# Weighted values between output pieces: one attention's tiles are multiplied earlier or later, and an output product starts with the passes whose operands are ready

## The chip, the cores and the metric

The kernel runs on one core of one Trainium2 chip. A core has five engines with an instruction list each: TensorE (matmuls, into the eight PSUM banks), VectorE, ScalarE, GpSimd and SyncE (here only the queue that issues DMAs). They run their lists in order and meet by semaphores. The metric is the device time of one execution in microseconds, as the median of the runs.

## The reference

One pass over 256 tokens of width 1024, in fp32, through two blocks: an even layer (a sliding-window attention beside a state-space mixer), an odd layer (a stick-breaking attention), each with a gated feed-forward layer; then a second block with a linear attention, a block-sparse attention, an attention over a memory, and a mixture of 32 experts. The change is in the output product of three attentions:

```python
# even layer
o_attn = swa_sink_attention(q, k, v, sinks[i])
o_ssm = s5_mixer(u, ...)
mixed = jnp.concatenate([o_attn, o_ssm], axis=-1) @ even_w_out[i]
# odd layer
mixed = stick_breaking_attention(q, k, v) @ odd_w_out[i]
# memory attention of the second block
o = jnp.einsum('bhqk,bkhd->bqhd', p, v).reshape(B, S, MEM_W)
return o @ w_co
```

Each attention has 8 heads of 64 (the memory attention 4 of 128): probabilities times values per head give the rows that the output matrix is multiplied with.

## The kernel before

Weights stream from HBM as pieces of 128 x 2048 fp32 (1 MB) into a ring of six slabs. SyncE loads a piece when the piece six places ahead in the stream has been used (`load`; the semaphore `piece_used` is TensorE's). Most products are made in three passes: each operand is split into a rounded part (`hi`, type fp32r) and the rest (`lo`), and `three_passes` (L1463 to L1465) adds hi x hi, hi x lo and lo x hi. The split of a weight piece is two steps: ScalarE rounds it (`piece_hi_part`, L892) into one of four further slabs, VectorE subtracts the rounded part from the piece, in place (`piece_lo_part`, L2275). The order of all these steps on each engine is written out by hand: the program of an engine is one long list, and a step that waits holds up all that stands behind it there.

An attention's tail goes as follows. `turn_probs` transposes each head's probabilities into a PSUM bank (L1612); VectorE copies the even heads out (`pt_even`, L2195), ScalarE the odd ones (`pt_odd`, L850). `weighted_values` (L1625, L1626) multiplies the values with them: a tile of four heads per bank, so two tiles, 0 and 1. A tile is new input of the output product, so it is split too: ScalarE rounds it into `MT_hi` (`out_hi_part`, L855), VectorE subtracts (`out_lo_part`, L2203). `output_part_split` then multiplies each output piece, which takes two of the eight row groups, for two blocks of 128 tokens and two halves of the 1024 columns: 8 products, 24 passes. The four sums lie in PSUM banks 4 to 7. `add_residual` (VectorE, L2215) adds them to X, `norm` (TensorE, L1330) transposes X for the next layer, and the feed-forward product begins.

The banks of all other results rotate: `TILE_PLAN` lists every result tile in the order in which TensorE opens it, tile n uses bank n mod 4, and opening it waits until the tile four places ahead has been copied out (`emptied`). So the plan must follow the program's order.

The three places:

- A, even layer: `even_out_b` has two pieces (the state-space rows), the first in plain fp32 (`output_part`, L1391), the second split; `even_out_a` has two (the attention's rows), both split (`even_hi_part`, L1044, and `even_lo_part`, L2560). The first four splits of the feed-forward layer, `ffn0` 0 to 3, use the slabs that hold this attention's scores and probabilities, so they stand behind its last step on ScalarE and VectorE.
- B, second half (`sb1`) of the odd layer's attention: `odd_out` has four pieces, two for each half of the heads.
- C, memory attention: `c_out` has two pieces.

The experts' weights follow; their loads start when the places they go to come free.

Of the kernel before, what the change touches and what calls it, by code (L numbers as in the profile page):

```python
# [101 lines left out]
def attention_tiles(name):  # L102
# [8 lines left out]
             + [("glu", ["a"] * 2), ("swa_pt", VA * 4), ("swa_o", ["v"] * 2), ("norm1", ["v"] * 4), ("norm2", ["v"] * 4), ("odd_q0", ["v"] * 2), ("odd_k0", ["v"] * 2), ("sb0_s", ["v"] * 8), ("odd_v0", VA),  # L111
                ("odd_q1", ["v"] * 2), ("odd_k1", ["v"] * 2), ("sb0_pt", VA * 4), ("sb0_o", ["v"] * 2), ("sb1_s", ["v"] * 8), ("odd_v1", VA),
                ("sb1_pt", VA * 4), ("sb1_o", ["v"] * 2)]
# [57 lines left out]
def build(nc, a, out):  # L171
    with ExitStack() as ctx:
# [643 lines left out]
        def _(act):  # L816
# [253 lines left out]
            for half in range(2):  # L1070
# [27 lines left out]
                pt_odd(name, A1, 384)  # L1098
                for i in range(2):
                    out_hi_part(name + "_o", i, 4 * half + 2 * i)  # L1100
# [187 lines left out]
        def _(pe):  # L1288
# [93 lines left out]
            def output_part(name, pieces, first, opening, closing):  # L1382


                for n, i in enumerate(pieces, first):
                    w = piece(FIRST_PIECE[name] + i, 2)
                    for tb in range(2):
# [10 lines left out]
                    if n != closing:  # L1398
                        ins.then_inc(piece_used, 1)
# [10 lines left out]
            def output_part_split(name, pieces, first, opening, closing, hi, lo, ready=None, tiles=None):  # L1410

                for n, i in enumerate(pieces, first):
                    if tiles is not None:
                        wait_emptied(pe, tiles, n - first)
# [3 lines left out]
                    for tb in range(2):  # L1418
                        t = slice(tb * P, (tb + 1) * P)
                        for half in range(2):  # L1420
                            c = slice(half * 512, (half + 1) * 512)
                            for kk in range(2):
                                kt = 2 * n + kk
                                ins = three_passes(ps[:, 4 + 2 * tb + half, :], (hi[:, kt, t], lo(kt)[:, t]),
                                                   (wh[:, kk, c], wl[:, kk, c]), n == opening and kk == 0, n == closing and kk == 1)
                                if kk == 0:
                                    pay_piece(ins)
                            if n == closing:
                                ins.then_inc(mix_full, 1)
                    if n != closing:  # L1430
                        ins.then_inc(piece_used, 1)
# [185 lines left out]
            def weighted_values(name, PT, v):  # L1617

                for t in range(2):
# [159 lines left out]
            wait_all_emptied(pe, "swa_o")  # L1779
            output_part_split("even_out_a", range(2), 0, 2, 1, MT_hi, even_lo_of)  # L1780
# [6 lines left out]
            for half in range(2):  # L1787
# [9 lines left out]
                if half == 0:  # L1797
                    feature_major_split("odd_q1", 2)
                    feature_major_split("odd_k1", 2)
                else:  # L1800
                    output_part_split("odd_out", range(2), 0, 0, 3, MT_hi, odd_lo_of)
                for part in range(2):
                    turn_probs(name, S1, (sb_expd, 2 * half + part + 1), range(4 * part, 4 * part + 4))
                wait_all_emptied(pe, f"odd_v{half}")
                weighted_values(name, A1, lambda h, kb: ov[:, kb, 512 * half + 64 * h:512 * half + 64 * h + 64])
# [1230 lines left out]
```

## Time and profile before

| what | value |
|---|---|
| runs | 1298.68, 1296.28, 1294.86 us, median 1296.28 |
| profiled execution | 1295.68 us, span 1293.9 us |
| mean granted TensorE clock | 0.942 |
| busy: TensorE, VectorE, ScalarE | 1132.7 us (88%), 691.6 us (53%), 464.2 us (36%) |
| moved by DMA | 343.54 MB, mean 266 GB/s |

The span runs from the first to the last instruction of the profiled execution; its own time is 1.8 us longer. The page cuts the span into 40 slices of 32.3 us. TensorE is nearly always busy in the first 28, and the DMA engines from the 26th on. A timeline row is one instruction or several of the same line in a row, with the idle time ahead of it and what ended that. One fp32 product shows as two records.

### The profile page before, as it was taken

The page shows a single profiled execution, that of the slowest core. Times are in us where ns is not written, and L with a number is a line of the kernel's source. Part 1 is how long each engine was busy: PE and PEld are TensorE (multiplying, and loading weights), DVE is VectorE, ACT ScalarE, POOL GpSimd, SP SyncE. Part 2 cuts the span into 40 slices and gives each one's busy share as a digit, 9 for nine tenths or more (in the row PEclk, how much of TensorE's full clock was granted, in tenths as well). Part 3 has the DMA queues.
Part 4 walks back from the last instruction along what each step waited for, and adds up shares of the span by engine and source line. Part 5 has one row for each costly group of instructions (what it writes and reads, how often), then busy time and mean ns, then how long its engine had stood idle before and what let it go on. Part 6 is the DMA issues. An engine that isn't in the chain of part 4 may idle for free.

```text
span 1293.9 us, 18701 instructions
## 1 busy us (share of the span) xinstructions
PE 1132.7 (88%) x7750; PEld 872.5 (67%) x7750; DVE 691.6 (53%) x980; ACT 464.2 (36%) x618; POOL 47.5 (4%) x102
## 2 busy tenths in 40 slices
PE   8999999999999999999999999998747556656665
PEld 8978888889998988888998999963213122222221
DVE  7976777788788787778477677642011010101022
ACT  5674433334766443335455545431001010101011
POOL 6410000000000000000000000001000000000000
PEclk9999999999999999999999999999778787888788
DMA  8334555554434365556653566899999999999996
GB/s 266 133 106 137 183 195 195 195 194 163 163 131 145 120 215 180 188 196 210 220 164 100 195 229 234 315 426 430 431 430 431 431 431 431 432 431 432 430 426 257
DMA packets 130046, 343.54 MB, mean 266 GB/s; under 512 B 10754, under 2 KB 100036, under 8 KB 115636
## 3 DMA queue, kind: packets, MB, share of 16 engines
q1 hardware_dynamic: 128188, 337.88, 68.4%
q0 software_dynamic: 1536, 4.33, 1.1%
q8 instruction: 54, 0.88, 0.3%
q10 hardware_dynamic: 248, 0.28, 0.1%
q14 instruction: 20, 0.16, 0.0%
HBM read 341.41 MB, written 2.62 MB: 266 GB/s over the span
## 4 chain that ended last, share of the span: by engine, by line
PE 70%; DMA 21%; DVE 3%; ACT 2%; SPq 2%; issue 1%; ACTq 0%; DVEq 0%
PE ps L1561 12%; PE ps L1463 10%; PE ps L1465 10%; PE ps L1464 10%; DMA ring<-in_w_exp_down_dram 8%; DMA ring<-in_w_exp_up_dram 7%; DMA ring<-in_w_exp_gate_dram 6%; PE ps L2059 6%; PE ps L1563 6%; PE ps L2089 3%; PE ps L1360 1%; PE ps L1375 1%; SPq L642 1%; PE ps L1330 1%; PE ps L1488 1%
## 5 line engine op out<-in xcount | busy, mean ns | idle before, releaser
L2275 DVE TENSOR_TENSOR piece_lo<-ring,piece_hi 128x2048 fp32r<-128x2048 f32 x118 | 266.7, 2284 | 26.2 <-ACT piece_hi L892 25.8
L892 ACT ACTIVATE piece_hi<-ring 128x2048 fp32r<-128x2048 f32 x118 | 223.4, 1914 | 141.5 <-PE ps L1465 80.2
L2059 PE MATMUL ps<-ring,arena 128*32 128x512 f32 x768 | 140.7, 710 | 101.1 <-DMA arena<-in_w_exp_up_dram 31.7
L1561 PE MATMUL ps<-HT_both,piece_hi 128*128 128x512 f32 x640 | 226.9, 399 | 0.0
L1563 PE MATMUL ps<-HT_both,piece_lo 128*128 128x256 f32 x640 | 179.7, 281 | 0.0
L2059 PEld LDWEIGHTS ps<-ring,arena 128*32 128x32 f32 x768 | 37.2, 128 | 195.9 <-issue 195.3
L1561 PEld LDWEIGHTS ps<-HT_both,piece_hi 128*128 128x128 f32 x640 | 120.3, 188 | 29.7
L1563 PEld LDWEIGHTS ps<-HT_both,piece_lo 128*128 128x128 f32 x640 | 120.9, 189 | 0.7
L1463 PE MATMUL ps<-HT_both,piece_hi 128*128 128x256 f32 x368 | 105.0, 285 | 0.0
L1464 PE MATMUL ps<-HT_both,piece_hi 128*128 128x256 f32 x368 | 104.1, 283 | 0.0
L1465 PE MATMUL ps<-HT_both,piece_lo 128*128 128x256 f32 x368 | 104.1, 283 | 0.0
L2089 PE MATMUL ps<-ring,arena 128*32 128x512 f32 x320 | 60.1, 740 | 39.3 <-DMA ring<-in_w_exp_down_dram 21.7
L2962 DVE SCALAR_TENSOR_TENSOR arena<-ps,sm,arena 128x512 f32<-128x512 f32 x8 | 6.0, 750 | 125.9 <-PE ps L2059 125.9
L2965 DVE COPY arena<-ps 128x512 f32<-128x512 f32 x8 | 5.5, 690 | 123.5 <-PE ps L2089 123.5
L1463 PEld LDWEIGHTS ps<-HT_both,piece_hi 128*128 128x128 f32 x368 | 70.6, 192 | 1.3 <-issue 1.2
L1464 PEld LDWEIGHTS ps<-HT_both,piece_hi 128*128 128x128 f32 x368 | 70.6, 192 | 0.0
L1465 PEld LDWEIGHTS ps<-HT_both,piece_lo 128*128 128x128 f32 x368 | 70.6, 192 | 0.0
L1463 PE MATMUL ps<-piece_hi,HB_hi 128*128 128x512 f32 x176 | 69.3, 394 | 0.0
L1465 PE MATMUL ps<-piece_hi,HB_lo 128*128 128x512 f32 x176 | 68.9, 391 | 0.0
L1464 PE MATMUL ps<-piece_lo,HB_hi 128*128 128x512 f32 x176 | 68.6, 390 | 0.0
L2089 PEld LDWEIGHTS ps<-ring,arena 128*32 128x32 f32 x320 | 16.3, 133 | 77.3 <-issue 77.3
L2059 PE MATMUL ps<-arena 128*32 128x512 f32 x232 | 67.1, 725 | 0.0
(496 smaller groups left out, 2085.9 us busy)
## 6 DMA issues: line engine op xcount, KB each, us to landing
ring<-in_w_exp_gate_dram SPq DMA_DIRECT2D x22, 2048.0 KB, 18.8
ring<-in_w_exp_up_dram SPq DMA_DIRECT2D x18, 2048.0 KB, 19.7
ring<-in_w_exp_down_dram SPq DMA_DIRECT2D x18, 2048.0 KB, 19.4
ring<-in_ffn_w_gate_dram SPq DMA_DIRECT2D x22, 1024.0 KB, 5.1
ring<-in_ffn_w_up_dram SPq DMA_DIRECT2D x22, 1024.0 KB, 5.2
ring<-in_ffn_w_down_dram SPq DMA_DIRECT2D x22, 1024.0 KB, 7.0
ring<-in_w_in_dram SPq DMA_DIRECT2D x20, 1024.0 KB, 5.2
ring<-in_odd_w_in_dram SPq DMA_DIRECT2D x12, 1024.0 KB, 5.0
```

The source lines that it names most:

```text
L642: sp.dma_start(pairs[side][e].rearrange("p (k c) -> p k c", k=src.shape[1]), src)\
L892: act.activation(piece_hi[:, h % HI_SLABS, :], ring[:, k % RING, :], ACT.Copy).then_inc(hi_made, 1)
L1330: ins = pe.transpose(banks[kt // 2][:, c:c + P], (X if raw else XN)[:, tb, kt * P:(kt + 1) * P], ident[:, :])
L1360: ins = pe.matmul(b[:, f * T:(f + 1) * T], w[:, kt, (2 * half + f) * P:(2 * half + f + 1) * P], src[:, kt, :], start=(kt == 0), stop=(kt = ...
L1463: pe.matmul(out, sh, mh, start=start, stop=False, skip_group_check=True)
L1464: pe.matmul(out, sh, ml, start=False, stop=False, skip_group_check=True)
L1465: return pe.matmul(out, sl, mh, start=False, stop=stop, skip_group_check=True)
L1561: pe.matmul(b, hi[:, kt, c], HT_both[:, :, kt * T:(kt + 1) * T], start=kt == 0, stop=False, skip_group_check=True)
L1563: ins = pe.matmul(b[:, 1, :], lo[:, kt, c], HT_hi[:, kt, :], start=False, stop=kt == KT - 1, skip_group_check=True)
L2059: ins = pe.matmul(ps[own, 2 + up, :], mGT[:, kt, own], w[e][:, k4 if team0 or halves else kt, :], start=(kt == 0), stop=(kt == KT - 1))
L2089: ins = pe.matmul(ps[own, 4 + c, :], mHT[:, 2 * half + f, own], w[e][:, f, c * 512:(c + 1) * 512], start=(half == f == 0), stop=(half == f ...
L2275: ve.tensor_tensor(piece_lo[k % RING][:, :], ring[:, k % RING, :], piece_hi[:, h % HI_SLABS, :].bitcast(F32), ALU.subtract).then_inc(split, 1)
```

## The change

Three changes of order, and of the waits that go with it.

A: the first `even_out_b` piece is multiplied for token block 0, then tile 0 of the weighted values, then token block 1; the other transposes; the second `even_out_b` piece; then tile 1; then `even_out_a`. B: piece 0 and block 0 of piece 1, transposes of heads 0 to 3, block 1 of piece 1, tile 0, transposes of heads 4 to 6, block 0 of piece 2, the last transpose, tile 1, block 1 of piece 2, piece 3. C: the order on TensorE stays, ScalarE rounds tile 0 of the weighted values ahead of the second `c_out` piece.

In all three, a piece whose rows are new weighted values starts (in token block 0) with the two passes on the rounded part, all four products of the block, after a wait for ScalarE alone; then it waits for VectorE's subtraction and makes the four passes on the rest. The tile plan follows, and ScalarE and VectorE take their steps in the new order.

```diff
-             + [("glu", ["a"] * 2), ("swa_pt", VA * 4), ("swa_o", ["v"] * 2),
+             + [("glu", ["a"] * 2), ("swa_pt", VA * 2), ("swa_o", ["v"]), ("swa_pt", VA * 2), ("swa_o", ["v"]),
...
             even_hi_part(1, "even_out_a", 0)
+            out_hi_part("swa_o", 0, 0)
             even_hi_part(2, "even_out_a", 1)
             pt_odd("swa", PT0, 384, 8, 5)
-            for i in range(2):
+            for i in (1,):
                 out_hi_part("swa_o", i, 2 * i)
...
+                else:
+                    for i in range(2):
+                        pt_odd(name, A1, 384, 4 * i + 4, 4 * i + 1)
+                        out_hi_part(name + "_o", i, 4 + 2 * i)
...
             pt_odd("c", PT3, 512, 4)
+            out_hi_part("c_o", 0, 0)
             piece_hi_part("c_out", 1)
-            for i in range(2):
-                out_hi_part("c_o", i, 2 * i)
+            out_hi_part("c_o", 1, 2)
...
-            def output_part_split(name, pieces, first, opening, closing, hi, lo, ready=None, tiles=None):
+            def output_part_split(name, pieces, first, opening, closing, hi, lo, ready=None, tiles=None, blocks=(0, 1)):
...
                     if tiles is not None:
-                        wait_emptied(pe, tiles, n - first)
+                        pe.wait_ge(out_hi, 2 * SPLIT_TILES.index(tiles) + n % 2 + 1)
...
+                        if tiles is not None and tb == 0:
+                            for half, kk in steps:
+                                pay_piece(pe.matmul(out(half), hi[:, 2 * n + kk, t], wh[:, kk, c(half)], start=opens(kk),
+                                                    stop=False, skip_group_check=True))
+                                pe.matmul(out(half), hi[:, 2 * n + kk, t], wl[:, kk, c(half)], start=False, stop=False,
+                                          skip_group_check=True)
+                            wait_emptied(pe, tiles, n % 2)
+                            for half, kk in steps:
+                                ins = pe.matmul(out(half), lo(2 * n + kk)[:, t], wh[:, kk, c(half)], start=False,
+                                                stop=closes(kk), skip_group_check=True)
...
-            output_part("even_out_b", (0,), 2, 2, 1)
+            output_part("even_out_b", (0,), 2, 2, 1, blocks=(0,))
+            weighted_values("swa", PT0, values, (0,))
+            output_part("even_out_b", (0,), 2, 2, 1, blocks=(1,))
             turn_probs("swa", S0, (swa_probs, 2), range(4, 8))
-            weighted_values("swa", PT0, lambda h, kb: qkv[:, kb, 640 + 64 * (h // 4):704 + 64 * (h // 4)])
             pe.wait_ge(s_mixin, 2)
             even_lo_of = lambda kt: even_lo[:, kt if kt < 4 else kt - 2, :]
             output_part_split("even_out_b", (1,), 3, 2, 1, MT_hi, even_lo_of)
-            wait_all_emptied(pe, "swa_o")
-            output_part_split("even_out_a", range(2), 0, 2, 1, MT_hi, even_lo_of)
+            weighted_values("swa", PT0, values, (1,))
+            output_part_split("even_out_a", range(2), 0, 2, 1, MT_hi, even_lo_of, tiles="swa_o")
...
+                    out_of(0)
+                    out_of(1, blocks=(0,))
+                    turn_probs(name, S1, (sb_expd, 3), range(4))
+                    out_of(1, blocks=(1,))
+                    wait_all_emptied(pe, "odd_v1")
+                    weighted_values(name, A1, values, (0,))
+                    turn_probs(name, S1, (sb_expd, 4), range(4, 7))
+                    out_of(2, "sb1_o", (0,))
+                    turn_probs(name, S1, (sb_expd, 4), (7,))
+                    weighted_values(name, A1, values, (1,))
+                    out_of(2, "sb1_o", (1,))
+                    out_of(3, "sb1_o")
...
+            out_lo_part("swa_o", 0, 0, even_lo[:, 0:2, :])
             even_lo_part(1, "even_out_a", 0)
             pt_even("swa", PT0, 384, 8, 4)
-            for i in range(2):
-                out_lo_part("swa_o", i, 2 * i, even_lo[:, 2 * i:2 * i + 2, :])
             even_lo_part(2, "even_out_a", 1)
+            out_lo_part("swa_o", 1, 2, even_lo[:, 2:4, :])
             for n in range(4):
                 piece_lo_part("ffn0", n)
...
+                else:
+                    for i in range(2):
+                        pt_even(name, A1, 384, 4 * i + 4, 4 * i)
+                        piece_lo_part("odd_out", 2 + i)
+                        out_lo_part(name + "_o", i, 4 + 2 * i, odd_lo[1][:, 2 * i:2 * i + 2, :])
```

ScalarE at place A, before. `even_hi` are the rounded output pieces, `MT_hi<-ps` the rounded tiles of weighted values, `ring<-ps` the copies of probabilities, `piece_hi` the rounded pieces of the feed-forward layer.

```order
L1049 ACTIVATE MT_hi_57<-arena 128x4x128
L1044 ACTIVATE even_hi1_61<-ring 128x2048
L1044 ACTIVATE even_hi2_62<-ring 128x2048
L850 ACTIVATE ring<-ps 128x384 x2
L855 ACTIVATE MT_hi_57<-ps 128x512 x2
L892 ACTIVATE piece_hi_49<-ring 128x2048 x4
L877 ACTIVATE HT_both_56<-ps,cols 128x256 x8
```

And now, on the same engine:

```order
L1049 ACTIVATE MT_hi_57<-arena 128x4x128
L1044 ACTIVATE even_hi1_61<-ring 128x2048
L855 ACTIVATE MT_hi_57<-ps 128x512
L1044 ACTIVATE even_hi2_62<-ring 128x2048
L850 ACTIVATE ring<-ps 128x384 x2
L855 ACTIVATE MT_hi_57<-ps 128x512
L892 ACTIVATE piece_hi_49<-ring 128x2048 x4
L877 ACTIVATE HT_both_56<-ps,cols 128x256 x8
```

Tile 0 has moved up by one output piece and two copies; tile 1 still stands directly ahead of the four roundings of the feed-forward layer.

VectorE at place A, before: `even_lo<-ps` are the tiles' second parts, `piece_lo` with `even_hi` the output pieces' and with `piece_hi` the feed-forward pieces', `X<-X,ps` the residual sums.

```order
L2570 TENSOR_TENSOR even_lo_63<-arena,MT_hi_57 128x4x128
L2560 TENSOR_TENSOR piece_lo2_52<-ring,even_hi1_61 128x2048
L2195 COPY ring<-ps 128x384 x2
L2203 TENSOR_TENSOR even_lo_63<-ps,MT_hi_57 128x512 x2
L2560 TENSOR_TENSOR piece_lo3_53<-ring,even_hi2_62 128x2048
L2275 TENSOR_TENSOR piece_lo4_54<-ring,piece_hi_49 128x2048
L2275 TENSOR_TENSOR piece_lo5_55<-ring,piece_hi_49 128x2048
L2275 TENSOR_TENSOR piece_lo0_50<-ring,piece_hi_49 128x2048
L2275 TENSOR_TENSOR piece_lo1_51<-ring,piece_hi_49 128x2048
L2215 TENSOR_TENSOR X<-X,ps 128x512 x4
```

And now (line numbers are 38 higher):

```order
L2608 TENSOR_TENSOR even_lo_63<-arena,MT_hi_57 128x4x128
L2241 TENSOR_TENSOR even_lo_63<-ps,MT_hi_57 128x512
L2598 TENSOR_TENSOR piece_lo2_52<-ring,even_hi1_61 128x2048
L2233 COPY ring<-ps 128x384 x2
L2598 TENSOR_TENSOR piece_lo3_53<-ring,even_hi2_62 128x2048
L2241 TENSOR_TENSOR even_lo_63<-ps,MT_hi_57 128x512
L2313 TENSOR_TENSOR piece_lo4_54<-ring,piece_hi_49 128x2048
L2313 TENSOR_TENSOR piece_lo5_55<-ring,piece_hi_49 128x2048
L2313 TENSOR_TENSOR piece_lo0_50<-ring,piece_hi_49 128x2048
L2313 TENSOR_TENSOR piece_lo1_51<-ring,piece_hi_49 128x2048
L2253 TENSOR_TENSOR X<-X,ps 128x512 x4
```

Tile 0 has moved ahead of an output piece, tile 1 behind one; the four splits and the residual sums follow tile 1.

VectorE at place B, before (`arena<-ps` are the copies of probabilities, `odd_lo1` the tiles' second parts, `piece_lo3` and `piece_lo4` output pieces 2 and 3, `piece_lo5` and `piece_lo0` the first two of the feed-forward layer):

```order
L2195 COPY arena<-ps 128x384 x4
L2275 TENSOR_TENSOR piece_lo3_53<-ring,piece_hi_49 128x2048
L2203 TENSOR_TENSOR odd_lo1_59<-ps,MT_hi_57 128x512 x2
L2275 TENSOR_TENSOR piece_lo4_54<-ring,piece_hi_49 128x2048
L2275 TENSOR_TENSOR piece_lo5_55<-ring,piece_hi_49 128x2048
L2275 TENSOR_TENSOR piece_lo0_50<-ring,piece_hi_49 128x2048
L2215 TENSOR_TENSOR X<-X,ps 128x512 x4
```

And now:

```order
L2233 COPY arena<-ps 128x384 x2
L2313 TENSOR_TENSOR piece_lo3_53<-ring,piece_hi_49 128x2048
L2241 TENSOR_TENSOR odd_lo1_59<-ps,MT_hi_57 128x512
L2233 COPY arena<-ps 128x384 x2
L2313 TENSOR_TENSOR piece_lo4_54<-ring,piece_hi_49 128x2048
L2241 TENSOR_TENSOR odd_lo1_59<-ps,MT_hi_57 128x512
L2313 TENSOR_TENSOR piece_lo5_55<-ring,piece_hi_49 128x2048
L2313 TENSOR_TENSOR piece_lo0_50<-ring,piece_hi_49 128x2048
L2253 TENSOR_TENSOR X<-X,ps 128x512 x4
```

Tile 1 has moved behind output piece 3; the two feed-forward splits follow it.

## Rows read from the trace of the kernel before

**Rows 1.** The page: busy us of TensorE; DMA busy tenths in 40 slices.
```profile
PE 1132.7 (88%) x7750; PEld 872.5 (67%) x7750; DVE 691.6 (53%) x980; ACT 464.2 (36%) x618; POOL 47.5 (4%) x102
...
DMA  8334555554434365556653566899999999999996
```

**Rows 2.** Busy time by stretch: us, each engine's busy us (count), PEclk, DMA share, GB/s.
```profile
118.00:305.00 187.00, 187.00 (x1021) 160.92 (x1020) 134.68 (x135) 72.06 (x56) 0.00 (x0) 1.00 0.54 185
420.00:604.00 184.00, 184.00 (x995) 158.03 (x995) 137.45 (x135) 73.23 (x52) 0.00 (x0) 1.00 0.53 183
...
834.00:850.00 16.00, 15.69 (x77) 13.00 (x76) 6.91 (x11) 5.98 (x11) 0.85 (x4) 1.00 1.00 420
850.00:862.00 12.00, 9.64 (x83) 8.96 (x81) 8.62 (x49) 6.18 (x14) 0.00 (x0) 1.00 1.01 428
...
902.00:910.00 8.00, 1.29 (x12) 0.23 (x8) 0.75 (x1) 0.69 (x1) 0.00 (x0) 0.81 1.00 430
910.00:914.00 4.00, 4.00 (x24) 1.14 (x20) 0.00 (x0) 0.00 (x0) 0.00 (x0) 0.52 1.02 438
```

**Rows 3.** Timeline of TensorE at place A: start, us, line, tiles, [idle before].
```profile
87.76 7.03 PE L1391 MATMUL ps<-ring,MT 128*128 128x512 f32 x16
94.63 1.47 PE L1612 MATMUL ps<-ident,ring 128*128 128x128 f32 x12
96.33 0.66 PE L1625 MATMUL ps<-ring,arena 128*64 128x256 f32 x4 [0.23 <-DVE ring L2195]
...
99.14 0.50 PE L1463 MATMUL ps<-even_hi,MT_hi 128*128 128x512 f32 x1
...
104.71 0.39 PE L1463 MATMUL ps<-even_hi,MT_hi 128*128 128x512 f32 x1
...
116.19 1.75 PE L1330 MATMUL ps<-ident,X 128*128 128x128 f32 x14 [0.21 <-DVE X L2215]
```

**Rows 4.** Timeline of ScalarE at place A.
```profile
91.07 3.72 ACT L1044 ACTIVATE even_hi<-ring 128x2048 fp32r<-128x2048 f32 x2
...
99.24 0.60 ACT L855 ACTIVATE MT_hi<-ps 128x512 fp32r<-128x512 f32 x1 [0.70 <-PE ps L1626]
99.73 5.51 ACT L892 ACTIVATE piece_hi<-ring 128x2048 fp32r<-128x2048 f32 x3
```

**Rows 5.** Timeline of VectorE at place A.
```profile
102.75 6.69 DVE L2275 TENSOR_TENSOR piece_lo<-ring,piece_hi 128x2048 fp32r<-128x2048 f32 x3
112.04 2.29 DVE L2275 TENSOR_TENSOR piece_lo<-ring,piece_hi 128x2048 fp32r<-128x2048 f32 x1 [2.60 <-ACT piece_hi L892]
114.25 2.47 DVE L2215 TENSOR_TENSOR X<-X,ps 128x512 f32<-128x512 f32 x4
```

**Rows 6.** The chain that ended last, at place A: start, us, what.
```profile
104.90 5.17 DMA ring<-in_ffn_w_up_dram
```

**Rows 7.** Timeline of TensorE at place B.
```profile
399.49 1.47 PE L1612 MATMUL ps<-ident,arena 128*128 128x128 f32 x12
401.53 1.58 PE L1612 MATMUL ps<-ident,arena 128*128 128x128 f32 x12 [0.57 <-ACT arena L1095]
...
406.24 0.50 PE L1463 MATMUL ps<-piece_hi,MT_hi 128*128 128x512 f32 x1 [0.32 <-DVE odd_lo L2203]
...
417.25 0.93 PE L1330 MATMUL ps<-ident,X 128*128 128x128 f32 x7
```

**Rows 8.** Timeline of TensorE at place C.
```profile
837.57 0.50 PE L1463 MATMUL ps<-piece_hi,MT_hi 128*128 128x512 f32 x1 [0.31 <-DVE c_lo L2203]
```

**Rows 9.** Timeline of ScalarE at place B.
```profile
401.38 0.85 ACT L850 ACTIVATE arena<-ps 128x384 f32<-128x384 f32 x2
...
406.45 3.72 ACT L892 ACTIVATE piece_hi<-ring 128x2048 fp32r<-128x2048 f32 x2
```

**Rows 10.** Timeline of VectorE at place B.
```profile
407.26 6.69 DVE L2275 TENSOR_TENSOR piece_lo<-ring,piece_hi 128x2048 fp32r<-128x2048 f32 x3
...
417.45 0.69 DVE L2215 TENSOR_TENSOR X<-X,ps 128x512 f32<-128x512 f32 x1 [0.68 <-PE ps L1465]
```

More of the change, by code:

```diff
@@ L1380, in token_major, with output_part @@
                     owe()
-            def output_part(name, pieces, first, opening, closing):
+            def output_part(name, pieces, first, opening, closing, blocks=(0, 1)):
                 for n, i in enumerate(pieces, first):
                     w = piece(FIRST_PIECE[name] + i, 2)
-                    for tb in range(2):
+                    for tb in blocks:
                         for half in range(2):
@@ L1397, in output_part @@
                                 ins.then_inc(mix_full, 1)
-                    if n != closing:
+                    if n != closing and 1 in blocks:
                         ins.then_inc(piece_used, 1)
@@ L1417, in output_part_split @@
                     wh, wl = even_piece(name, i) if name in EVEN_SPLIT else split_piece(FIRST_PIECE[name] + i, 2)
-                    for tb in range(2):
+                    steps = [(half, kk) for half in range(2) for kk in range(2)]
+                    for tb in blocks:
                         t = slice(tb * P, (tb + 1) * P)
[L1420 to L1428, printed above, removed]
+                        out = lambda half: ps[:, 4 + 2 * tb + half, :]
+                        c = lambda half: slice(half * 512, (half + 1) * 512)
+                        opens = lambda kk: n == opening and kk == 0
+                        closes = lambda kk: n == closing and kk == 1
+                        if tiles is not None and tb == 0:
[8 more added lines that the diff above has]
+                                                stop=closes(kk), skip_group_check=True)
+                                if closes(kk):
+                                    ins.then_inc(mix_full, 1)
+                            continue
+                        for half, kk in steps:
+                            kt = 2 * n + kk
+                            ins = three_passes(out(half), (hi[:, kt, t], lo(kt)[:, t]), (wh[:, kk, c(half)], wl[:, kk, c(half)]),
+                                               opens(kk), closes(kk))
+                            if kk == 0:
+                                pay_piece(ins)
+                            if closes(kk):
@@ L1615, in turn_probs, with weighted_values @@
                     ins.then_inc(bank_full, 1)
-            def weighted_values(name, PT, v):
-                for t in range(2):
+            def weighted_values(name, PT, v, tiles=(0, 1)):
+                for t in tiles:
                     b = open_tile(pe, name + "_o", t)
@@ L1799, in _ @@
                     feature_major_split("odd_k1", 2)
-                else:
[L1801 to L1805, printed above, removed]
-            output_part_split("odd_out", range(2, 4), 2, 0, 3, MT_hi, odd_lo_of, tiles="sb1_o")
+                values = lambda h, kb: ov[:, kb, 512 * half + 64 * h:512 * half + 64 * h + 64]
+                if half == 0:
+                    for part in range(2):
+                        turn_probs(name, S1, (sb_expd, part + 1), range(4 * part, 4 * part + 4))
+                    wait_all_emptied(pe, "odd_v0")
+                    weighted_values(name, A1, values)
+                else:
+                    out_of = lambda i, tiles=None, blocks=(0, 1): output_part_split("odd_out", (i,), i, 0, 3, MT_hi, odd_lo_of,
+                                                                                    tiles=tiles, blocks=blocks)
+                    out_of(0)
[10 more added lines that the diff above has]
+                    out_of(3, "sb1_o")
             norm(3, wait=False, closes="odd_out")
```

24 lines of the change are left out of this document (12 added, 12 removed).

## The prediction

> **What bounds the kernel now.** I read the page's busy shares and its 40 slices first: TensorE is busy 88% of the span, and the DMA engines read 8 in the 26th slice and 9 from the 27th on [rows 1]. So the program has two halves, and the stages that the change touches lie in the first or on the seam. The table by stretch says it more sharply: in the two feed-forward stages (118 to 305 us and 420 to 604 us) TensorE is busy for the whole stretch, at a DMA share of 0.54 and 0.53, while from 834 us the DMA share is 1.00 [rows 2]. What shortens or lengthens the program before 834 us reaches the end in full, since the expert weights start that much earlier or later; what happens behind it on the engines is hidden, as long as the queue does not run dry. Then I read the timeline of each engine at the three places that the diff names.
>
> *Place A* (first attention's output product). TensorE does the plain piece (8 fp32 products, 7.03 us), four transposes, both tiles of weighted values, then three rounded pieces; it stands still for 0.23 us ahead of the weighted values and 0.21 us in the norm transposes, where it waits for VectorE's residual sums [rows 3]. ScalarE rounds the second tile at 99.24 and goes straight on to round weight pieces of the feed-forward layer, three in 5.51 us [rows 4]. VectorE subtracts behind it, three in 6.69 us, then has a gap, a fourth at 112.04, and only then the residual sums, from 114.25 [rows 5]. The chain of waits says why the fourth was late: its DMA was issued at 104.90 and took 5.17 us [rows 6]. So at the end of this place VectorE, not TensorE, is late, by a little.
>
> *Place B* (second half of the stick-breaking attention): pauses of 0.57 us ahead of the last transposes and 0.32 us ahead of the third output piece [rows 7]. *Place C* (memory attention) has one of 0.31 us ahead of the product [rows 8].
>
> **The change part by part.** No arithmetic is added or dropped: the same matmuls, copies and subtractions run, in another order. All the pauses together that it could take away are 0.23+0.21+0.57+0.32+0.31 = 1.64 us. That is the ceiling of the gain on TensorE. What matters is what the new order makes late.
>
> *Place A.* Before, both tiles of weighted values stood ahead of the rounded pieces; now the second stands behind the first rounded piece. TensorE's new sequence, from the same start at 87.76: half the plain piece 3.45 (half of 94.63 − 87.76), tile 0 of the weighted values 1.4 (half of 99.14 − 96.33), the other half 3.45, four transposes 1.5, the first rounded piece 5.5 (104.71 − 99.14 = 5.57, with the start), tile 1 another 1.4 [rows 3]. That ends at 87.76 + 16.7 = 104.5, or 104.7 with the drain of the last product. Nothing in it waits: tile 0's copies follow the transposes that end at the start of this sequence, half a piece earlier, and ScalarE rounds tile 0 between two other roundings (the first of the pair at 91.07 ends at 92.9 [rows 4], when tile 0 is full). TensorE then ends the place near 115.4 instead of 115.6: the pause at the weighted values is gone.
>
> But ScalarE and VectorE run their lists in order. On both, tile 1's step stands ahead of all four splits of the feed-forward pieces. Tile 1 was full near 99.2 (ScalarE took it at 99.24 [rows 4]); it is now full at 104.7, 5.5 us later. ScalarE: 104.7 + 0.6 = 105.3, then pieces at 1.84 each (5.51/3): 107.1, 109.0, 110.8, 112.7. The fourth is no longer late by its DMA: TensorE frees its slot at 103.1, it lands at 108.3 by the 5.17 of [rows 6]. VectorE needs 2.2 per piece (6.69/3 = 2.23 [rows 5]), so it is now the slower: 107.2, 109.4, 111.6, 113.8, end 116.0. The residual sums start at 116.0 instead of 114.25: **1.75 us later**. They take 2.47 for four, and TensorE's norm transposes go on with the third of them: 116.19 before, 117.95 now. TensorE waits some 2.5 us there, with two transposes in between. Since TensorE never waits in 118 to 305 [rows 2], nothing behind gives this back: +1.75. Bounds: if the splits took no longer than the last product, −0.44 (both pauses gone); if each of the four handoffs in the chain (tile full, rounded, split, summed) costs 0.3 more, which is what TensorE's waits for another engine's last step look like here (0.21 to 0.32 [rows 3, 7]), +3.0. I take +1.75, since the chain is made of durations that rows show.
>
> *Place B.* The same rearrangement, finer. The third output piece starts at 406.24 and the norm at 417.25, so a piece is 5.45 (5.5 with the pause) [rows 7], and the first one began two pieces before 399.49, at 388.6. New sequence: one piece and a half to 396.8, four transposes 1.47 to 398.2, the half piece to 401.0; tile 0 waits for ScalarE's copies of heads 1 and 3, which follow the exponential and end at 402.2 [rows 9], so it ends near 402.95; three transposes 1.1 to 404.05; half a piece to 406.8, the last transpose to 407.2, tile 1 to 408.55; half a piece and a piece to 416.75. TensorE gains 0.5 of the 0.89. Here too ScalarE's next roundings stand behind tile 1: before at 406.45 [rows 9], now 408.75 + 0.6 = 409.35. Two pieces: 411.2 and 413.1; VectorE: 411.25, 413.45, end 415.65. Before, its three subtractions from 407.26 ended at 413.9 and the residual sums then ran at TensorE's pace to 418.1 [rows 10]. Now they start at 415.65, and the third, which the norm's third transpose needs, is done at 415.65 + 3 × 0.62 = 417.5; before, that transpose ran at 417.25 + 0.2. The half microsecond of TensorE is given back: 0.0. Bounds −0.5 (VectorE in time) and +1.0 (0.25 more at each of four handoffs).
>
> *Place C.* ScalarE rounds tile 0 ahead of a weight piece instead of behind it, and the product may begin with its two passes on the rounded values: the 0.31 pause [rows 8] goes. The DMA queues are full from 834 us on [rows 2], and the transfer that waits for this attention waits for its second tile of values, which the change does not move. So 0.0 at the end; −0.3 if it counted.
>
> Sum: 1.75 + 0.0 + 0.0. The profiled execution took 1295.68 us (span 1293.9 and 1.8 around it): 1297.4. Its time lies 0.6 below the median of the three runs, 1296.28, and from that the sum is 1298.0. I go half way, from a base of 1296.0, and forecast **1297.7 us**.
>
> **The rivals.** (1) *The pauses decide.* ScalarE's and VectorE's holds lie under TensorE's work and the change gains what it takes away. For it: TensorE is the busy engine, and place B's sums come out close. Against it: in place A VectorE already ended the stage before, and its four splits cannot begin before tile 1. Price: −0.44 − 0.5 − 0.3 at the most, so 1294.8.
>
> (2) *The clock falls at the longer pause.* In place A TensorE stands nearly still for some 2.5 us, where it paused 0.21. If that is enough to bring the granted clock down to its lower level (1.2 of 2.4 GHz), the opening products run at half speed for a time. In 902 to 910 us TensorE is busy 1.29 of 8 us, and the 4 us behind it run at 0.52 of full clock; in 850 to 862 it is idle for 2.4 of 12 us in several pauses and keeps 1.00 [rows 2]. The new pause, in two parts, is nearer to the second row. Price: 4 us of work at half speed is 2 us lost at 0.5 a microsecond; with a second such stretch 4. So 1297.7 + 2 to 4: 1299.7 to 1301.7, slower than before. It decides from the point where 118 us on is granted less than 1.00. The Trainium skill warns of this (TensorE: Matmul & The Clock Gate, section HAM oscillation): waits between bursts of matmuls can re-throttle the array at each of them. By that rule the sum would be the rival's; by the row it stays 1297.7.
>
> (3) *Place B slips too*, by its upper bound, with A at its own: 1296.0 + 3.0 + 1.0 = 1300.0. For it: the chain there has as many handoffs and no slack. Against it: its steps all have rows.
>
> That the order is not what it says is no rival: the rows of the two kernels' lists show the moved steps.
>
> **How the numbers follow.** The forecast's chance is 0.72, (1) 0.12, (2) 0.06, (3) 0.10. Within 0.3% (3.9 us, about what a measurement of this kernel can tell) lie the forecast, nearly all of (1) and most of (3), so no change 0.89; slower is the upper part of (2) and (3) and what I have not seen, 0.08; faster needs more than twice the ceiling of the pauses, 0.03. The range runs from just below rival (1), 1294.6, to just above (3), 1300.8, which also takes in the scatter of the three runs (1294.86 to 1298.68).
>
> **What would show it.** Right: the residual sums at place A start near 116, behind four subtractions in a row without a gap; ScalarE idle from about 98 to 104.7; TensorE waiting for VectorE's residual sums for over 1 us near 117; everything behind shifted by 1.5 to 2 us, the norm of place B included; DMA share 1.00 from about 836. Wrong: tile 1 full before 103, splits that overlap the last product, or a shift at 305 us unlike the one at 118. The forecast fails as a whole if the span changes by more than the shift at 834 us.

## The result, and the profile after

The changed kernel takes 1298.68 us in the median of 13 runs (1297.02 to 1299.89); the kernel before takes 1295.58 in the 13 runs beside them. The ratio is 1.0018, with a 95% interval from 1.0011 to 1.0025: slower, by 1.4 to 3.2 us, which is inside the 0.3% that the prediction calls no change. In a second session (below) the ratio was 1.0022 [1.0013, 1.0031]. The forecast was 1297.7, the range 1294.6 to 1300.8. The profiled execution took 1298.68 us; its span is 1297.0, against 1293.9 before.

The page still has the two halves of [rows 1]; here are TensorE's busy time and the DMA engines' 40 slices.

```profile
PE 1133.8 (87%) x7750; PEld 872.2 (67%) x7750; DVE 690.7 (53%) x980; ACT 464.1 (36%) x618; POOL 47.5 (4%) x102
...
DMA  8323555555434365555653556899999999999996
```

**Place A.** First TensorE's timeline: start, duration, line, tiles, and in brackets the idle time ahead.

```profile
96.58 0.47 PE L1485 MATMUL ps<-even_hi,MT_hi 128*128 128x512 f32 x1
...
102.22 0.66 PE L1647 MATMUL ps<-ring,arena 128*64 128x256 f32 x4
...
115.91 0.41 PE L1336 MATMUL ps<-ident,X 128*128 128x128 f32 x2 [1.01 <-DVE X L2253]
117.01 2.63 PE L1336 MATMUL ps<-ident,X 128*128 128x128 f32 x14 [0.69 <-DVE X L2253]
119.30 0.56 PE L1503 MATMUL ps<-HT_both,piece_hi 128*128 128x256 f32 x1
```

Then ScalarE's two rows and VectorE's three from the same stretch.

```profile
103.83 0.60 ACT L855 ACTIVATE MT_hi<-ps 128x512 fp32r<-128x512 f32 x1 [6.48 <-PE ps L1648]
104.33 7.32 ACT L892 ACTIVATE piece_hi<-ring 128x2048 fp32r<-128x2048 f32 x4
```

```profile
104.53 0.69 DVE L2241 TENSOR_TENSOR even_lo<-ps,MT_hi 128x512 fp32r<-128x512 f32 x1 [5.24 <-ACT MT_hi L855]
106.27 8.90 DVE L2313 TENSOR_TENSOR piece_lo<-ring,piece_hi 128x2048 fp32r<-128x2048 f32 x4 [1.04 <-ACT piece_hi L892]
115.08 2.48 DVE L2253 TENSOR_TENSOR X<-X,ps 128x512 f32<-128x512 f32 x4
```

In this execution the place starts at 86.68 and not at 87.76 as in [rows 3], so times are compared from there. The pause ahead of the weighted values is gone. ScalarE stands 6.48 us until the second tile of weighted values is full and then rounds four pieces in a row; VectorE subtracts four behind it without a gap, and its residual sums start 28.40 us after the place does, where it was 26.49 [rows 3, 5]. TensorE now waits for them 1.01 and 0.69 us.

One thing more shows in the busy time by stretch (us, the busy time of TensorE, weight loads, VectorE, ScalarE and GpSimd with counts, the granted clock, the DMA share, GB/s).

```profile
114.00:115.00 1.00, 0.90 (x4) 0.40 (x3) 1.00 (x1) 0.00 (x0) 0.00 (x0) 1.00 0.02 8
115.00:116.00 1.00, 0.09 (x1) 0.12 (x2) 1.00 (x3) 0.00 (x0) 0.00 (x0) 1.00 0.00 0
116.00:117.00 1.00, 0.32 (x2) 0.08 (x2) 1.00 (x3) 0.00 (x0) 0.00 (x0) 1.00 0.00 0
117.00:118.00 1.00, 0.99 (x8) 0.99 (x9) 0.55 (x1) 0.51 (x2) 0.00 (x0) 0.85 0.00 0
118.00:119.00 1.00, 1.00 (x6) 1.00 (x5) 0.53 (x2) 1.00 (x4) 0.00 (x0) 0.50 0.52 110
...
121.00:122.00 1.00, 1.00 (x10) 1.00 (x10) 0.70 (x2) 1.00 (x3) 0.00 (x0) 0.94 0.59 208
```

After the wait TensorE is fully busy again, at 0.50 of its full clock (1.2 of 2.4 GHz) until 121 us. Fourteen norm transposes take 2.63 us where they took 1.75 [rows 3].

**Place B.** TensorE at the first tile of weighted values, ScalarE at the second, and VectorE behind it.

```profile
403.35 0.65 PE L1647 MATMUL ps<-arena 128*64 128x256 f32 x2
403.83 0.38 PE L1648 MATMUL ps<-arena 128*64 128x128 f32 x2
404.30 0.66 PE L1647 MATMUL ps<-arena 128*64 128x256 f32 x4
...
405.75 1.20 PE L1634 MATMUL ps<-ident,arena 128*128 128x128 f32 x9
```

```profile
411.60 0.60 ACT L855 ACTIVATE MT_hi<-ps 128x512 fp32r<-128x512 f32 x1 [1.01 <-PE ps L1648]
412.10 3.71 ACT L892 ACTIVATE piece_hi<-ring 128x2048 fp32r<-128x2048 f32 x2
```

```profile
414.04 4.49 DVE L2313 TENSOR_TENSOR piece_lo<-ring,piece_hi 128x2048 fp32r<-128x2048 f32 x2 [1.04 <-ACT piece_hi L892]
418.45 2.47 DVE L2253 TENSOR_TENSOR X<-X,ps 128x512 f32<-128x512 f32 x4
```

Four sums in one group, 2.47 us: before, the last of them followed TensorE's products one by one [rows 10]; now VectorE is behind, as at place A, and the sums start at 418.45.

**Place C.** The pause of [rows 8] is gone: the product's two passes on the rounded values begin without a wait.

```profile
839.85 0.58 PE L1433 MATMUL ps<-piece_hi,MT_hi 128*128 128x512 f32 x1
```

**Where the time goes, by stretches.** The start of place A (the first plain output product) and the last transpose of each norm can be read in every kernel's TensorE rows; the norms' view gives the latter to a tenth of a microsecond. From these come the differences below, for the two kernels and the experiments that follow. The last column runs from the issue of the expert weights' load near 832 us to the end of the span.

| profiled execution | start of A, us | A to norm 2 | norm 2 to 3 (place B) | norm 4 to 5 (place C) | expert load to end |
|---|---|---|---|---|---|
| before | 87.76 | 217.0 | 114.1 | 244.1 | 461.3 |
| before, again | 87.12 | 216.8 | 114.1 | 244.1 | 461.6 |
| after | 86.68 | 220.5 | 114.7 | 243.6 | 461.5 |
| after, again | 86.45 | 219.1 | 114.6 | 243.5 | 462.5 |
| change at A only | 89.62 | 220.5 | 114.1 | 244.1 | 461.3 |
| change at A and B | 87.34 | 220.5 | 114.6 | 244.1 | 461.3 |
| change at B only | 89.37 | 217.1 | 114.6 | 244.2 | 461.5 |
| change at C only | 86.64 | 216.8 | 114.1 | 243.6 | 461.3 |
| after, TensorE kept busy | 86.90 | 219.0 | 114.6 | 243.5 | 461.5 |
| before, sums made late | 88.08 | 220.4 | 114.1 | 244.1 | 463.1 |
| the same, TensorE kept busy | 89.66 | 218.7 | 114.1 | 244.1 | 461.9 |
| after, two splits early at A | 87.52 | 216.8 | 114.6 | 243.5 | 461.3 |
| the same, one early at B too | 88.49 | 216.8 | 114.2 | 243.6 | 462.3 |

The kernels share everything ahead of place A, yet it starts anywhere from 86.45 to 89.66. That scatter belongs to the run; it is 3 us, where times of one kernel lie 4 us apart. The middle columns hardly scatter, and carry the findings.

Part of the scatter is the granted clock again. In all thirteen executions TensorE waits 0.53 and 0.31 us and then 0.96 or 0.97 us ahead of the `glu` product of the state-space mixer. Here are that product's rows in the kernel before and in the second profile of the change:

```profile
77.68 8.76 PE L1764 MATMUL ps<-arena,ring 128*128 128x256 f32 x32 [0.96 <-DVE sm L2524]
```

```profile
77.12 7.14 PE L1786 MATMUL ps<-arena,ring 128*128 128x256 f32 x32 [0.96 <-DVE sm L2562]
```

In nine executions the clock is then 0.50 for about three microseconds (78 to 81 us in the first row's), and from the start of this product to place A takes 10.0 to 10.2 us. In four (the change twice, the change with TensorE kept busy, C alone) it stays at 1.00, and the same way takes 9.3 to 9.4. These four start place A at 86.45 to 86.90, the nine at 87.12 or later. The three that start it last, from 89.37 on, also show 0.50 from 12 to 14 us, where the kernel before has 1.00. What decides it from run to run is not shown.

### The profile page after: what moved, and what is told of

It reads as the page before. It is cut to its first block, busy times and chain, and to the rows that moved or that the text cites. A ratio compares the mean times of both kernels' runs of the same rounds, so it can differ in the third digit from the quotient of the medians.

```text
span 1297.0 us, 18704 instructions
## 1 busy us (share of the span) xinstructions
PE 1133.8 (87%) x7750; PEld 872.2 (67%) x7750; DVE 690.7 (53%) x980; ACT 464.1 (36%) x618; POOL 47.5 (4%) x102
## 4 chain that ended last, share of the span: by engine, by line
PE 70%; DMA 21%; DVE 4%; ACT 2%; SPq 1%; issue 1%; DVEq 0%; POOL 0%; POOLq 0%; ACTq 0%
PE ps L1583 12%; PE ps L1485 10%; PE ps L1487 10%; PE ps L1486 10%; DMA ring<-in_w_exp_down_dram 8%; DMA ring<-in_w_exp_up_dram 6%; DMA ring<-in_w_exp_gate_dram 6%; PE ps L2097 6%; PE ps L1585 6%; PE ps L2127 3%; PE ps L1366 1%; PE ps L1381 1%; DVE piece_lo L2313 1%; PE ps L1336 1%; SPq L642 1%
```

## The experiments

The theory after the two profiles: place A loses by two steps, the late residual sums and a clock that falls behind the wait; B loses by the same lateness; C's gain disappears under the DMA. Each experiment was timed beside the kernel before on the same chip, with 11 runs of its own (the last, the kernel before again, is one profiled run); the interval is some 0.2% wide, so steps of half a microsecond are decided by the stretches above, not by the times.

**The change at place A alone.**

```
-  ("sb1_pt", VA * 2), ("sb1_o", ["v"]), ("sb1_pt", VA * 2), ("sb1_o", ["v"])
+  ("sb1_pt", VA * 4), ("sb1_o", ["v"] * 2)          # and the rest of B and C as before
```

> The change at place A alone; places B and C as in the kernel before. Theory: A carries nearly all of the loss, by two steps: the residual sums ahead of norm 1 end some 1.9 us later against the place's start, and the granted clock then falls to 0.50 for some 3 us, which costs another 1.6. So 3.0 to 3.5 us over the kernel before (ratio 1.0023 to 1.0027), and about 0.5 below or equal to the kernel with the whole change. Rival (B and C carry most, A only the 1.9 and the clock by chance): 1.5 to 2.0 us over the kernel before, and a granted clock of 1.00 through the first norm.

Measured: 1298.8 us, ratio 1.0026 [1.0017, 1.0035]. TensorE's two rows at norm 1 and the two stretches behind them:

```profile
118.74 0.41 PE L1331 MATMUL ps<-ident,X 128*128 128x128 f32 x2 [1.01 <-DVE X L2246]
119.84 2.77 PE L1331 MATMUL ps<-ident,X 128*128 128x128 f32 x14 [0.70 <-DVE X L2246]
```

```profile
120.00:121.00 1.00, 1.00 (x8) 1.00 (x8) 0.39 (x1) 0.68 (x2) 0.00 (x0) 0.69 0.05 6
121.00:122.00 1.00, 1.00 (x7) 1.00 (x6) 0.70 (x2) 1.00 (x4) 0.00 (x0) 0.50 0.72 182
```

The same two waits, and the clock falls again. From A to norm 2 the kernel needs 3.4 us more than before (220.48 against 217.04), and behind that nothing: place A carries most of the loss.

**The whole change, with TensorE kept busy in the wait.** The kernel has a table of transposes that nobody reads, which can be put ahead of a norm; before and after leave it empty.

```
-FILLERS = {}
+FILLERS = {1: (18, 0)}
```

> The whole change, and 18 extra transposes on TensorE whose results nobody reads, in the wait for the residual sums ahead of norm 1. Theory: the clock fell since TensorE stood nearly idle for about 2 us there; with the fillers it stays at 1.00 through norm 1 and the opening products, and 1.0 to 1.6 us come back: 1.5 to 2.0 us over the kernel before. Rival (the clock falls for another reason, or the late residual sums alone make the loss): the granted clock again falls to about 0.50 or the time stays 3 us over the kernel before.

Measured: 1297.97 us, ratio 1.0015 [1.0006, 1.0024].

```profile
114.95 2.13 PE L1320 MATMUL ps<-ident 128*128 128x128 f32 x18
116.92 2.06 PE L1336 MATMUL ps<-ident,X 128*128 128x128 f32 x16
```

```profile
118.00:119.00 1.00, 1.00 (x11) 1.00 (x10) 0.31 (x1) 1.00 (x4) 0.00 (x0) 1.00 0.52 87
```

The fillers cover the wait, the clock stays at 1.00, and A to norm 2 takes 219.0 in place of 220.5: the 1.5 us expected of the clock, in this execution. The time alone doesn't separate this kernel from the one without fillers (intervals 1.0006 to 1.0024 and 1.0011 to 1.0025).

**The whole change, with two splits taken early at A.** Pieces 0 and 1 of the feed-forward weights are rounded and subtracted ahead of the second tile, while both engines wait for it (ScalarE's list; VectorE's alike).

```
-            for i in (1,):
-                out_hi_part("swa_o", i, 2 * i)
-            for n in range(4):
+            for n in (0, 1):
+                piece_hi_part("ffn0", n)
+            out_hi_part("swa_o", 1, 2)
+            for n in (2, 3):
                 piece_hi_part("ffn0", n)
```

> The whole change, but at place A ScalarE rounds and VectorE subtracts pieces 0 and 1 of the first feed-forward weights while both wait for the second tile of weighted values, instead of behind it. Theory: the loss at A is only the queue of splits behind that tile; with two of the four taken ahead the residual sums start as early as the last output product allows (112 to 115 us in the trace), the third norm transposes wait less than 0.5 us, the clock stays at 1.00, and 3.0 to 3.5 us come back: the kernel before within 0.5 us (B's 0.6 left). Rival (the clock or the late sums come from the products themselves, which end later): the time stays over 1.5 us above the kernel before.

Measured: 1295.65 us, ratio 1.0006 [0.9997, 1.0015]. VectorE, then TensorE:

```profile
99.94 4.49 DVE L2314 TENSOR_TENSOR piece_lo<-ring,piece_hi 128x2048 fp32r<-128x2048 f32 x2
...
112.49 1.28 DVE L2254 TENSOR_TENSOR X<-X,ps 128x512 f32<-128x512 f32 x2
114.30 0.69 DVE L2254 TENSOR_TENSOR X<-X,ps 128x512 f32<-128x512 f32 x1 [0.53 <-PE ps L1488]
```

```profile
115.47 1.91 PE L1337 MATMUL ps<-ident,X 128*128 128x128 f32 x16
```

Two subtractions are done by 104.4, the sums wait for the products again (PE in the bracket), and the sixteen transposes run in one piece. A to norm 2 takes 216.8; the two profiles of the kernel before have 217.0 and 216.8. So the whole loss at A hung on what was queued behind the second tile. The products' new order by itself costs nothing there, and shows no gain.

**One split early at B too.** Piece 0 of the second feed-forward weights goes ahead of the second tile at B.

```
+                    piece_hi_part("ffn1", 0)
                     pt_odd(name, A1, 384, 8, 7)
                     out_hi_part(name + "_o", 1, 6)
```

> As the kernel with the early splits at A, and at place B piece 0 of the second feed-forward weights is split ahead of the second tile of weighted values too. Theory: B's loss of about 0.6 us is the same queue; it goes as well, and the kernel comes out 0.3 to 1.0 us under the kernel before (ratio 0.9992 to 0.9998). Rival (B's loss comes from the pauses between the products, or the end is set by the DMA tail): no difference from the kernel with early splits at A alone.

Measured: 1295.53 us, ratio 0.9998 [0.9989, 1.0007]: no difference from the kernel before. The expected 0.3 to 1.0 us under the kernel before did not appear in the time, which can't be told from that of the kernel with early splits at A alone either. In the stretches B did come back, 114.2 in place of 114.6, so B's loss was the same queue; but it only comes back to what it was. No version here beats the kernel before.

**The kernel before, with the sums made late.** Three additions whose result nobody reads delay VectorE's residual sums; nothing of the change is in this kernel.

```
             for n in range(4):
                 piece_lo_part("ffn0", n)
+            for n in range(3):
+                o.done(ve.tensor_tensor(scratch[:, :], X[:, 0, 0:400], X[:, 1, 0:400], ALU.add))
             add_residual(0)
```

> The kernel before, and three small additions on VectorE whose result nobody reads, ahead of the residual sums of norm 1: nothing of the change, the late sums alone. Theory: the sums start 1.7 to 2.1 us later, TensorE waits for them as it does with the change, the granted clock falls to about 0.50 through norm 1 and the opening products, and the kernel is 3.0 to 4.0 us slower than the kernel before (some 1.6 of it by the clock). Rival (the clock falls by the order of the output products, or by something else that the change moves): 1.00 throughout and 1.5 to 2.1 us.

Measured: 1299.11 us, ratio 1.0023 [1.0014, 1.0032]. VectorE, TensorE and one stretch:

```profile
114.55 1.78 DVE L2581 TENSOR_TENSOR scratch<-X 128x400 f32<-128x400 f32 x3
116.36 2.48 DVE L2216 TENSOR_TENSOR X<-X,ps 128x512 f32<-128x512 f32 x4
```

```profile
117.20 0.41 PE L1331 MATMUL ps<-ident,X 128*128 128x128 f32 x2 [1.12 <-DVE X L2216]
118.31 2.25 PE L1331 MATMUL ps<-ident,X 128*128 128x128 f32 x14 [0.70 <-DVE X L2216]
```

```profile
120.00:121.00 1.00, 1.00 (x7) 1.00 (x6) 1.00 (x4) 1.00 (x4) 0.00 (x0) 0.50 0.83 249
```

With the output products in the old order, 1.78 us of delay make nearly the same two waits (1.12 and 0.70 us), the same 0.50, and 220.4 from A to norm 2, the changed kernel's 220.5 within a tenth. The new order of the products is not needed for the fall of the clock; the wait for late sums suffices. The six executions with 0.2 us of wait or none at norm 1 (the kernel before twice, B alone, C alone, and both with early splits) keep 1.00 there.

**The same late sums, with TensorE kept busy.** The kernel above with the fillers' table of the second experiment.

> The same late sums, with the 18 extra transposes on TensorE in the wait. Theory: the clock stays at 1.00, and only the lateness is left, 1.7 to 2.3 us over the kernel before: 1 to 1.6 less than without the extra transposes. Rival: the same time with and without them.

Measured: 1298.19 us, ratio 1.0016 [1.0007, 1.0025].

```profile
117.48 2.13 PE L1315 MATMUL ps<-ident 128*128 128x128 f32 x18
119.44 2.06 PE L1331 MATMUL ps<-ident,X 128*128 128x128 f32 x16
```

A to norm 2 takes 218.7, 1.7 us above before and 1.7 below the kernel without fillers. So 3.4 us at A fall into two halves: 1.7 for the late sums and 1.7 for the clock. Again the times point this way (3.4 and 2.5 us above the medians of before) without separating the two kernels.

**The change at B alone, and at C alone.** Each leaves the two other places as before.

> The change at place B alone. Theory: from norm 2 to norm 3 0.5 to 0.6 us more than in the kernel before, by the piece of the second feed-forward weights that is rounded and subtracted behind the second tile; it stays to the end, 0.3 to 0.7 us, below what the times can tell from none. Rival (the 0.6 at B is a consequence of the later start, or scatter): the stretch from norm 2 to norm 3 takes as long as in the kernel before, 114.1 us.

> The change at place C alone. Theory: norm 5 comes 0.5 to 0.6 us earlier against norm 4 than in the kernel before, and the end doesn't: the loads of the experts' weights were under way since ahead of place C and fill the DMA engines to the end, so the time is that of the kernel before within 0.3 us. Rival (what C gains is kept, and only lost by chance in the other runs): 0.5 us under the kernel before.

Measured: B 1296.91 us, ratio 1.0004 [0.9995, 1.0013]; C 1295.31 us, ratio 0.9996 [0.9987, 1.0005]. Neither time can be told from no change. By the stretches B costs 0.5 us between norms 2 and 3 on its own, without any delay or clock at A. C gains 0.5 us between norms 4 and 5, in all six profiles that have it, and in none of the seven without. Whether the end keeps it is read from the load of the expert weights, in the kernel before and in the one with C alone (SyncE's queue; start, us):

```profile
832.57 0.91 SPq L580 DMA_DIRECT2D ring<-in_w_exp_up_dram  x2
```

```profile
831.19 0.91 SPq L580 DMA_DIRECT2D ring<-in_w_exp_up_dram  x2
```

From there to the end are 461.3 us in both (spans 1293.9 and 1292.5), though norm 5 came half a microsecond earlier in the second. With one exception at 463.1 and four between 461.6 and 462.5, the thirteen executions lie at 461.3 to 461.5, with and without C. The DMA engines are full from that load on [rows 2], and place C lies behind it.

**The changed kernel again, A and B together, and the kernel before again.** By its stretches the first profile of the change costs 1.9 + 1.6 + 0.6 = 4.1 us from A on, more than the 1.4 to 3.2 of its runs. Something in that profile does not happen each time.

> The whole change once more. By the stretches of its first profile it costs 4.1 us from the start of place A on (1.9 late sums, 1.6 clock, 0.6 at place B), while its first runs show only 3.1 over the kernel before, interval 1.4 to 3.2. Theory: the stretches hold in each execution (place A to norm 2 about 220.5 us, clock 0.50 ahead of 121 us), place A starts at another time in each by up to 3 us, whatever the kernel, and the two samples of runs differ by that alone: 3.1 to 4.4 us over the kernel before here. Rival (the clock falls in some executions only): a profile with place A to norm 2 near 219 us, a granted clock of 1.00 at norm 1, or 2.5 us and less over the kernel before.

> The change at places A and B, place C as in the kernel before. Theory: what place C gains is lost by the end, so the time is that of the whole change within 0.5 us, 3.1 to 4.4 us over the kernel before, and the clock falls in this profile too. Rival (place C's 0.5 us counts at the end): 0.5 us over the whole change in the same session.

> The kernel before once more, for a second profile. Theory: the start of place A moves by 1 us or more against the first profile (87.76 us), and the stretches behind it do not, within 0.3 us: 217.0 from there to norm 2, 114.1 to norm 3. Rival (the place's start belongs to the order of the kernel): 87.8 within 0.3 us.

Measured: the change 1298.6 us, ratio 1.0022 [1.0013, 1.0031], in a session whose runs of the kernel before had a median of 1296.39; A and B 1299.17 us, ratio 1.0018 [1.0009, 1.0027]. The second profile of the changed kernel:

```profile
115.71 0.41 PE L1336 MATMUL ps<-ident,X 128*128 128x128 f32 x2 [1.01 <-DVE X L2253]
116.81 1.75 PE L1336 MATMUL ps<-ident,X 128*128 128x128 f32 x14 [0.69 <-DVE X L2253]
```

```profile
115.00:116.00 1.00, 0.29 (x2) 0.20 (x2) 1.00 (x2) 0.00 (x0) 0.00 (x0) 1.00 0.00 0
116.00:117.00 1.00, 0.31 (x4) 0.19 (x3) 1.00 (x3) 0.00 (x0) 0.00 (x0) 1.00 0.00 0
117.00:118.00 1.00, 1.00 (x11) 1.00 (x11) 0.35 (x1) 0.72 (x2) 0.00 (x0) 1.00 0.03 10
118.00:119.00 1.00, 1.00 (x12) 1.00 (x10) 0.73 (x2) 1.00 (x4) 0.00 (x0) 1.00 0.77 170
```

The same kernel, the same two waits, and the clock stays at 1.00: fourteen transposes in 1.75 us, and 219.1 from A to norm 2 in place of 220.5. Here my theory fell and the rival held: the clock falls in some executions only. Among the five profiles with this wait left open, four show the fall (the whole change, A and B, A alone, and the delayed kernel before) and this one doesn't. In A and B together it fell (220.5). That also limits what the fillers show: 1.00 in two executions of two, against one of five without. That they keep the clock up is likely, and not shown.

Whether place C's gain counts at the end, the times taken side by side leave open: the median of A and B is 0.6 us above that of the whole change, as the rival has it, while its ratio is the lower of the two (1.0018 against 1.0022). In the trace the load of the expert weights comes 226.4 or 226.5 us behind norm 4 in all thirteen executions, and from there to the end A and B need 461.3 us and the whole change 461.5 and 462.5: no gain of C is seen. The kernel before, again, started place A at 87.12, 0.6 us earlier and not a full one as expected, and had the stretches of its first profile within 0.3 us. With the kernels that leave A as it was the start lies anywhere from 86.64 to 89.66, with the others from 86.45 to 89.62: it belongs to the run, not to the order.

## Why the prediction was right or wrong, step by step

The verdict that it gave most weight, no change beyond 0.3%, held, and the median lies in the range. But the runs resolve smaller steps than the 0.3% that it named: the whole interval lies above 1, so the kernel is slower, by an amount that the prediction called no change. The sum was too small: 1.7 us over its base of 1296.0, against 3.1 and 2.2 us between the medians of the two sessions. That 1297.7 came within 1.0 us of 1298.68 is in part luck, as the base lay 0.4 us above the 1295.58 measured beside it. Its parts:

- **Place A, the late sums: right.** The second tile filled as late as reckoned, four splits in a row stood behind it, and the sums started 28.40 us after the place's start; the prediction's 116.0 less 87.76 is 28.24. Without the clock's part A costs 2.0 to 2.3 us in the second profile of the change (219.05 against 217.04 and 216.78), where 1.75 was forecast. Taking two splits out of that queue removed all of it, so the cause is shown.
- **The clock: the step that failed.** It said of the new pause that it "is nearer to the second row", the stretch from 850 to 862 us that kept 1.00 [rows 2], and gave the fall 0.06. It fell in four of the five profiled executions with such a wait, and in one of the two of this kernel. Its price was set at 2 to 4 us and was 1.5 to 1.7. With the fall came the prediction's own sign of being wrong, two unlike shifts: against the start of place A, norm 1 comes 2.6 us later and norm 2 3.5; without it, in the second profile, 1.9 and 2.0. The step held the new pause against a stretch of several short ones, by its total of idle time (2.4 of 12 us), and passed over a place in the same trace that spoke for a fall: waits of 0.53, 0.31 and 0.96 us between 71 and 78 us are followed by 0.50 until 81. Finer slices alone would not have told. In the stretch that kept 1.00, TensorE is busy 0.22, 0.51 and 0.61 of three microseconds side by side (857 to 860 us, around a wait of 1.27). The new wait reads 0.09 and 0.32 in the first profile, and the clock fell; 0.26 and 0.30 with A alone, and it fell; 0.29 and 0.31 in the second profile, and it did not. The Trainium skill (TensorE: Matmul & The Clock Gate, section HAM oscillation) warns of waits that re-throttle the array. Of this wait the trace agrees, with 0.50 until 121 us, though not in each execution; the 0.2 us at place B and the pauses at 850 to 862 did not do it.
- **Place B: mis-sized, 0.0 for what measured 0.5 to 0.6.** The step was that the first tile's weighted values end near 402.95, with 402.2 for the copies that they wait for. The changed kernel comes to this place 2.4 us later, so that is 405.35. The copies came as reckoned; but only four of the tile's sixteen records (two of its eight products) had gone ahead of them, and the other twelve took from 404.30 to 405.75, about 1.45 us where I had left 0.75. Of that, 0.4 us reached the sums through the second tile: forecast 415.65 + 2.4 = 418.05, measured 418.45.
- **Place C: right, 0.0 at the end.** The local gain was 0.5 us rather than 0.31. It ended under the full DMA queue, as said.
- **The rivals.** The second came true in part: some executions, and less than its price. The third (A at its upper bound of 3.0) has the right sign, but A reached 3.4 by the clock and not by handoffs. The first did not happen; taking the splits early removed the cost, but no gain from the pauses shows at A (216.8, as in the second profile of the kernel before).

Open stays how often the clock falls when no profile is taken. If it fell each time, the whole change would cost 4.1 us by the stretches; if never, 2.5. The ratios, 1.4 to 3.2 and 1.7 to 4.0 us, hold the second. The first session's leaves out the first; the second session's ends 0.1 us short of it, which is less than the stretches themselves differ between two profiles of one kernel. So a share of falls fits both.

## What to carry to other kernels

When work is moved behind a later tile, read what stands queued behind that tile on the engines that take it over: here four splits in order, not the products, set the end, and moving two of them ahead gave all of it back. A wait on TensorE that grows from 0.2 to 1.7 us can have a second price in the clock behind it, in some executions and not in others, so price it apart, as a chance. Look at the granted clock in one-microsecond slices rather than over a stage, in more than one profile, and look for every fall in the trace of the kernel before. When a kernel's start scatters by 3 us, compare stretches between fixed instructions; effects of 0.5 us stood out there that 11 runs could not show.

## What the runs showed of the hardware

The granted clock behind one and the same wait differs between executions of one kernel: 0.50 for about three microseconds in one profile, 1.00 in the other, with waits equal to the hundredth (1.01 and 0.69 us). At 0.50 fourteen transposes took 2.63 us in place of 1.75, and the fall cost 1.5 to 1.7 us to norm 2. With eighteen transposes that nobody reads in the wait it stayed at 1.00 in both executions that had them. Behind three other waits, of 0.53, 0.31 and 0.96 or 0.97 us between 71 and 80 us in every execution, it was 0.50 for about three microseconds in nine executions and 1.00 in four.
